# Two RMS norms moved into the projections ahead of them, with six product banks instead of eight in the mixer's

**Trace summary.** The page is one execution under the profiler, slowest core; times in us unless marked ns, Lnnn a source line. Parts: engine busy times, 40 slices in busy tenths (PEclk is TensorE's granted clock), DMA queues, the critical chain, the costliest instruction groups (busy, mean ns, idle before and its releaser), DMA issues. The chain is left out here.

```text
span 3100.7 us, 37094 instructions
## 1 busy us (share of the span) xinstructions
PE 2657.7 (86%) x13026; PEld 2120.0 (68%) x13026; DVE 1507.1 (49%) x2598; ACT 1175.8 (38%) x1674; POOL 591.6 (19%) x452
## 2 busy tenths in 40 slices
PE   4999699989639999999729999688897978899996
PEld 3887666669627777777617887477797865555586
DVE  4442711122349999999561240566532024555522
ACT  5222411111127777777441251232323134344431
POOL 0000000000024444444401270223210000022120
PEclk8999899999659999999959999899998989999998
DMA  3110211111149999999563491667631212000121
GB/s 93 34 48 21 49 41 41 34 56 54 64 145 380 352 345 349 350 350 358 188 205 111 125 285 45 169 148 160 135 106 30 80 43 41 8 12 15 42 93 62
DMA packets 270046, 408.21 MB, mean 132 GB/s; under 512 B 93051, under 2 KB 186875, under 8 KB 269788
## 3 DMA queue, kind: packets, MB, share of 16 engines
q1 hardware_dynamic: 237200, 334.50, 33.4%
q0 software_dynamic: 21296, 54.63, 5.7%
q10 hardware_dynamic: 11420, 17.32, 1.9%
HBM read 354.88 MB, written 66.49 MB: 136 GB/s over the span
## 5 line engine op out<-in xcount | busy, mean ns | idle before, releaser
L157 DVE TENSOR_TENSOR moe_wg_low<-moe_wg_raw,moe_wg_high 128x1024 fp32r<-128x1024 f32 x128 | 261.2, 2098 | 33.8 <-ACT moe_wg_high L1403 33.7
L3146 ACT ACTIVATE lattn_pT<-ps 128x512 f32<-128x512 f32 (+1 forms) x160 | 91.9, 575 | 185.3 <-PE ps L3089 184.3
L1306 POOL TENSOR_TENSOR moe_wd_low<-moe_wd_raw,moe_wd_high 128x1024 fp32r<-128x1024 f32 x64 | 153.6, 2428 | 6.3 <-ACT moe_wd_high L1403 5.6
L1082 POOL IOTA route_gi<- 128x4 f32 x1 | 0.1, 138 | 793.3 <-POOLq L124 793.3
L3103 PE MATMUL ps<-lattn_pT,c_v 128*65 128x512 f32 (+3 forms) x384 | 149.8, 485 | 0.0
L157 DVE TENSOR_TENSOR moe_wu_low<-moe_wu_raw,moe_wu_high 128x1024 fp32r<-128x1024 f32 x128 | 147.7, 1210 | 0.1
L150 PE MATMUL ps<-moe_wg_high,moe_xT 128*128 128x512 f32 x256 | 104.3, 407 | 41.7 <-DVE moe_xT L157 38.2
L150 PE MATMUL ps<-ab_h,abp_w 128*128 128x512 f32 x336 | 134.5, 400 | 3.5 <-DVE abp_w L157 3.5
L151 PE MATMUL ps<-ab_h,abp_w 128*128 128x512 f32 x336 | 134.0, 399 | 0.0
L152 PE MATMUL ps<-ab_h,abp_w 128*128 128x512 f32 x336 | 133.8, 398 | 0.0
L2341 PE MATMUL ps<-att_qx,att_kx 65*128 65x256 f32 (+1 forms) x512 | 113.7, 355 | 17.8 <-DVE att_sT L2536 17.8
(11 more groups left out here) (528 smaller groups left out, 7754.7 us busy)
## 6 DMA issues: line engine op xcount, KB each, us to landing
moe_wg_raw<-in_w_e_gate_dram SPq DMA_DIRECT2D x128, 512.0 KB, 7.5
moe_wu_raw<-in_w_e_up_dram SPq DMA_DIRECT2D x128, 512.0 KB, 6.8
moe_wd_raw<-in_w_e_down_dram SPq DMA_DIRECT2D x128, 512.0 KB
qk_parts<-abp_high POOLq DMA_DIRECT2D x58, 256.0 KB, 12.2
qk_parts<-abp_full POOLq DMA_DIRECT2D x58, 256.0 KB, 12.2
abp_raw<-in_ab_w_in_dram SPq DMA_DIRECT2D x22, 512.0 KB, 5.3
proj_w_raw<-in_w_in_dram SPq DMA_DIRECT2D x20, 512.0 KB, 4.0
merge_raw<-in_w_in_dram SPq DMA_DIRECT2D x16, 512.0 KB, 5.6
```

The lines of the kernel that those rows point to most:

```text
L157: return dve.tensor_tensor(low, x, high.bitcast(F32), ALU.subtract)
L1306: pool.tensor_tensor(wd[1][:, f, :], wd[2][:, f, :], wd[0][:, f, :].bitcast(F32), ALU.subtract).then_inc(d_split_pool, 1)
L3146: act.activation(pT[:, g % SUMS, 0:total], ps[:, 4 + g % 2, 0:total], ACT.Exp, scale=C_SCALE).then_inc(e_done, 1)
```

**Starting point.**

| | us |
|---|---|
| median of 3 runs | 3098.52 |
| lowest and highest run | 3097.82 to 3103.03 |
| profiled execution, its own time | 3102.41 |
| profiled execution, its span | 3100.7 |
| PE busy in the span | 2657.7 (86%) |
| DVE busy in the span | 1507.1 (49%) |
| ACT busy in the span | 1175.8 (38%) |

**Reference program.**

```python
x = x + (merged @ w_out)                    # mixer's output projection
h = x * rsqrt(mean(x * x) + EPS) * g_ffn    # norm: rows for the experts, and h turned for the routing
y = hier_moe(h, ...)                        # routing logits h @ w_rg, h @ w_re, then experts
...
x = x + (o * silu(z)) @ w_out_2             # last projection (latent attention)
out = x * rsqrt(mean(x * x) + EPS) * final_norm_2
```

**Modification.** Each of the two norms is moved into the last chunk of the projection ahead of it. At step s DVE adds tile s, makes the variance of tile s-1 and the row pass of tile s-2; in the mixer TensorE turns tile s-3 behind product s, and ScalarE and DVE each copy one half of it out. ScalarE calls a square root early (`norm_warm`), so that its table is loaded ahead of the norm. The gain is fetched behind the projection's weights. In the mixer the turned tiles take PSUM banks 6 and 7, so the products go round 6 banks instead of 8, and the normed rows go through a ring of 4 tiles, which the row pass of tile 4 re-enters when tiles 0 to 3 have been stored. The turned tile `hT` is now allocated around the projection.

```diff
+def norm_warm(act, K, N):
+    act.activation(N["warm"][:, :], K["ones"][:, 0:1], ACT.Sqrt)
+
+def norm_sum(act, K, N, t, scratch):
+    if t >= 2:
+        act.wait_ge(N["summed"], t - 1)
+    square_sum(act, K, t, scratch, N["summed"])
+
+def norm_var(dve, K, N, t):
+    dve.wait_ge(N["summed"], t + 1)
+    dve.tensor_scalar(N["var"][:, t:t + 1], K["ss"][:, t:t + 1], 1.0 / D, EPS, ALU.mult, ALU.add).then_inc(N["var_ready"], 1)
+
+def norm_std(act, N, t):
+    act.wait_ge(N["var_ready"], t + 1)
+    act.activation(N["std"][:, t:t + 1], N["var"][:, t:t + 1], ACT.Sqrt).then_inc(N["std_ready"], 1)
+
+def norm_row_tile(dve, K, N, t, out):
+    dve.wait_ge(N["std_ready"], t + 1)
+    dve.reciprocal(N["rs"][:, t:t + 1], N["std"][:, t:t + 1]).then_inc(N["rs_ready"], 1)
...
+    dve.wait_ge(N["rs_ready"], t + 1)
+    dve.scalar_tensor_tensor(out=out, in0=K["X"][:, t, :], scalar=N["rs"][:, t:t + 1], in1=N["grow"][:, :],
+                             op0=ALU.mult, op1=ALU.mult).then_inc(N["ready"], 1)
+
+def norm_turn(pe, K, N, t, h, banks):
+    for q in range(2):
+        v = 2 * t + q
+        if q == 0:
+            pe.wait_ge(N["ready"], t + 1)
+        if v >= len(banks):
+            pe.wait_ge(N["act_out"] if q == 0 else N["dve_out"], (v - len(banks)) // 2 + 1)
+        for j in range(4):
+            mm = pe.transpose(K["ps"][:, banks[v % len(banks)], j * P:(j + 1) * P], h[:, t % h.shape[1], (4 * q + j) * P:(4 * q + j + 1) * P], K["ident"][:, :])
+        mm.then_inc(N["turned"], 1)
...
-def project_add(nc, K, mT, w_out, tag, x_dram=None, over_x=False):
+def project_norm(nc, K, mT, w_out, x_dram, g, hT, h_dram, tag, room=None):
...
+        HELD = 4
+        h = sc.sb("h", [P, HELD, D]) if room is None else room
...
+        BANKS = 6
...
+                sp.dma_start(N2["grow"][:, :], g.partition_broadcast(P)).then_inc(N2["g_loaded"], 16)
+                for t in range(NT):
+                    sp.wait_ge(N2["ready"], t + 1)
+                    sp.dma_start(h_dram[t * P:(t + 1) * P, :], h[:, t % HELD, :]).then_inc(first_stored if t < NT - HELD else N2["stored"], 16)
+                sp.wait_ge(N2["stored"], 16 * HELD)
...
+                norm_warm(act, K, N2)
                 act.wait_ge(w_split, 2 * CHUNKS)
+                for s in range(NT + 3):
+                    if s < NT:
+                        act.wait_ge(out_sem, LAST + s + 1)
+                        norm_sum(act, K, N2, s, raw[:, s % 2, :, :].rearrange("p k n -> p (k n)"))
+                    if 0 <= s - 1 < NT:
+                        norm_std(act, N2, s - 1)
+                    if s >= 3:
+                        t = s - 3
+                        act.wait_ge(N2["turned"], 2 * t + 1)
+                        act.activation(hT[:, 0:4, t * P:(t + 1) * P], turned_tile(K, t, 0, (6, 7)), ACT.Copy).then_inc(N2["act_out"], 1)
...
+                    for s in range(NT + 3 if n == CHUNKS - 1 else NT):
+                        if s < NT:
+                            u = n * NT + s
+                            dve.wait_ge(done, u + 1)
+                            dve.tensor_tensor(X[:, s, n * N:(n + 1) * N], X[:, s, n * N:(n + 1) * N], ps[:, u % BANKS, 0:N], ALU.add).then_inc(out_sem, 1)
+                        if n == CHUNKS - 1:
+                            if 0 <= s - 1 < NT:
+                                norm_var(dve, K, N2, s - 1)
+                            if 0 <= s - 2 < NT:
+                                if s - 2 >= HELD:
+                                    dve.wait_ge(first_stored, 16 * (NT - HELD))
+                                    dve.wait_ge(N2["turned"], 2 * (s - 2 - HELD) + 2)
+                                norm_row_tile(dve, K, N2, s - 2, h[:, (s - 2) % HELD, :])
+                            if s >= 3:
+                                t = s - 3
+                                dve.wait_ge(N2["turned"], 2 * t + 2)
+                                dve.tensor_copy(hT[:, 4:8, t * P:(t + 1) * P], turned_tile(K, t, 1, (6, 7))).then_inc(N2["dve_out"], 1)
...
-                        if u >= 8:
-                            pe.wait_ge(out_sem, u - 7)
+                        if u >= BANKS:
+                            pe.wait_ge(out_sem, u - BANKS + 1)
...
+                        if n == CHUNKS - 1 and t >= 3:
+                            norm_turn(pe, K, N2, t - 3, h, (6, 7))
+                for t in range(NT - 3, NT):
+                    norm_turn(pe, K, N2, t, h, (6, 7))
...
 def add_out(dve, K, O, N=None):
...
+        if N is not None and n == OUT_CHUNKS - 1:
+            if t >= 1:
+                norm_var(dve, K, N, t - 1)
+            if t >= 2:
+                norm_row_tile(dve, K, N, t - 2, X[:, t - 2, :])
...
+    if N is not None:
+        norm_var(dve, K, N, NT - 1)
+        norm_row_tile(dve, K, N, NT - 2, X[:, NT - 2, :])
+        norm_row_tile(dve, K, N, NT - 1, X[:, NT - 1, :])
...
 def latent_attention(...)   # SyncE: the gain behind the weights, then each row tile's store
+                sp.dma_start(N["grow"][:, :], gain.partition_broadcast(P)).then_inc(N["g_loaded"], 16)
+                for t in range(NT):
+                    sp.wait_ge(N["ready"], t + 1)
+                    sp.dma_start(out_dram[t * P:(t + 1) * P, :], K["X"][:, t, :]).then_inc(N["stored"], 16)
...
-                square_sums_out(act, K, O)
+                norm_warm(act, K, N)
+                act.wait_ge(O["w_split"], 2 * OUT_CHUNKS)
+                for s in range(NT + 1):
+                    if s < NT:
+                        act.wait_ge(O["added"], (OUT_CHUNKS - 1) * NT + s + 1)
+                        norm_sum(act, K, N, s, O["raw"][:, s % 2, :, :].rearrange("p k n -> p (k n)"))
+                    if s >= 1:
+                        norm_std(act, N, s - 1)
...
-        project_add(nc, K, K["X"], A["w_out"][0], "wout", x_dram=A["x"][0], over_x=True)
...
-                norm_transpose(nc, K, A["g_ffn"][0], "n2", h_dram)
+                project_norm(nc, K, K["X"], A["w_out"][0], A["x"][0], A["g_ffn"][0], K["hT"], h_dram, "wout")
...
-        norm_rows(nc, K, A["final_norm_2"], "nout", out, last=True)
```

More of the change, by code:

```diff
@@ L225, in _, with row_norm, turned_tile, norm_transpose @@
                     square_sum(act, K, t, squares[:, t % 2, :], summed)
-def norm_transpose(nc, K, g, tag, h_dram=None, halves=None):
-    by_row = h_dram is not None
-    assert not (by_row and halves is not None)
+def row_norm(sc, grow):
+    N = {n: sc.sb("norm_" + n, [P, NT]) for n in ("var", "std", "rs")}
+    N.update({n: sc.sem("norm_" + n) for n in ("g_loaded", "summed", "var_ready", "std_ready", "rs_ready", "ready", "stored", "turned", "act_out", "dve_out")})
+    N["grow"], N["warm"] = grow, sc.sb("norm_warm", [P, 1])
+    return N
+def norm_warm(act, K, N):
[13 more added lines that the diff above has]
+    dve.reciprocal(N["rs"][:, t:t + 1], N["std"][:, t:t + 1]).then_inc(N["rs_ready"], 1)
+    if t == 0:
+        dve.wait_ge(N["g_loaded"], 16)
+    dve.wait_ge(N["rs_ready"], t + 1)
[11 more added lines that the diff above has]
+        mm.then_inc(N["turned"], 1)
+def turned_tile(K, t, q, banks):
+    return K["ps"][:, banks[(2 * t + q) % len(banks)], :].rearrange("p (k c) -> p k c", c=P)
+def norm_transpose(nc, K, g, tag, halves):
     X, ps, ident = K["X"], K["ps"], K["ident"]
-    hT = K["hT"] if halves is None else None
     with ExitStack() as ctx:
@@ L242, in norm_transpose @@
         h = sc.sb("h", [P, NT, D])
[L243 to L247, removed]
+        g_loaded, var_ready, std_ready, rs_ready, h_act, h_dve, turned, out_act, out_dve = [sc.sem(n) for n in
+            ("g_loaded", "var_ready", "std_ready", "rs_ready", "h_act", "h_dve", "turned", "out_act", "out_dve")]
         units = [(half, k) for half in range(NH) for k in range(KT)]
@@ L251, in _ @@
             def _(sp):
[L252 to L259, removed]
+                sp.dma_start(gcol[:, :], g.rearrange("(k p) -> p k", p=P)).then_inc(g_loaded, 16)
             @block.scalar
@@ L264, in _ @@
                 act.activation(std[:, :], var[:, :], ACT.Sqrt).then_inc(std_ready, 1)
[L265 to L268, removed]
+                act.wait_ge(rs_ready, 1)
+                for t in range(1, NT, 2):
+                    act.activation(h[:, t, :], X[:, t, :], ACT.Copy, scale=rs[:, t:t + 1]).then_inc(h_act, 1)
                 act.wait_ge(g_loaded, 16)
                 for u, (half, k) in enumerate(units):
[L271 to L278, removed]
+                    act.wait_ge(turned, u + 1)
+                    act.activation(halves[:, 0, k, half * HALF:(half + 1) * HALF], ps[:, u % 8, :], ACT.Copy,
+                                   scale=gcol[:, k:k + 1]).then_inc(out_act, 1)
             @block.vector
@@ L286, in _ @@
                 dve.wait_ge(g_loaded, 16)
[L287 to L292, removed]
-                for u, (half, k) in enumerate(units):
[L294 to L302, removed]
+                for t in range(0, NT, 2):
```

(64 more changed lines are left out.)

**Estimate beforehand.** The prediction took each of the two places to be bounded by a serial tail behind a projection that keeps TensorE full. Terms of -10 us at the end and +1.6 us in the mixer gave 3090.1 us, range 3085.5 to 3094.5.

**Effect.** Run time stayed within half a per cent, down by 0.49%.

| | before | after |
|---|---|---|
| median | 3098.63 us (5 runs, 3097.82 to 3103.03) | 3086.74 us (5 runs, 3079.88 to 3087.54) |
| ratio of the runs, 95% interval | | 0.9951 (0.9938 to 0.9965) |
| span of the profiled execution | 3100.7 us | 3081.5 us |
| last addition of the mixer's projection, start | 776.65 us | 787.63 us |
| routing's first issue | 798.10 us | 797.10 us |

The medians differ by 11.9 us; the ratio, applied to the median of before, says 15.2 us (10.8 to 19.2). The two profiled executions differ by 19.2 us, and that is three differences: 1.0 us up to the routing's first issue, 11.3 us behind the last addition (19.81 us from its start to the span's end before, 8.50 after), and 6.9 us in between, where both kernels run the same code (2282.79 and 2275.90 us from the routing's first issue to the start of the last addition).

A forecast was written before the change was run, and what follows sets the result against it.

The forecast's parts named there:

- Ten microseconds off the end's tail: Kernel's end: three row passes of about 1.6 us remain behind the last addition, last ending near 3086.4 us; 10 us less.
- From the mixer's last addition to the routing's first issue, 11.5 us in place of 21.0: Mixer's projection: three row passes, last turning and copy, and last store's exposed landing need about 11.5 us; counted as -9.5.
- The ring of four tiles for the normed rows makes row 4 wait 0.8 us for stores: Mixer's projection: the four-tile ring makes row 4 wait for stores, perhaps 0.8 us more.
- Four turnings of a row tile cost TensorE 3.5 us ahead of the last product: Mixer's projection: four turnings of 8 transposes enter TensorE's path ahead of the last product, 3.5 us more.
- Six product banks instead of eight cost 5.8 us of standing and 1 us of lower clock: Mixer's projection: TensorE stands about 5.8 us until the first addition, perhaps 1 us more at lower clock; together 6.8 us.
- The mixer's sum, +1.6 us: Mixer's projection: -9.5 for the tail, +3.5 turnings, +0.8 ring, +6.8 banks; about 1.6 us slower.

**Why the prediction was right on the direction and short on the size.**

The cause of the faster time is the norm at the kernel's end. With that part alone the kernel took 0.9951 of the time of before (0.9936 to 0.9966), as the whole change did, and the stretch from the last addition's start to the span's end fell from 19.8 to 8.4 us. With the norm in the same block but its row passes still behind the last addition this stretch was 16.85 us. So 8.4 us come from the passes between the additions. The other 3.0 us are 3.9 us up to the first pass, where the barrier, the table load and the wait for the gain's fetch lay, and 0.4 us behind the last one, less the 1.4 us by which the passes in one row take longer (every 1.39 us instead of 1.21).

The forecast was 3090.1 us, 8.5 under before. The median is 3086.74, within its range; the ratio puts the effect at 15.2 us and the time at 3083.4, below the range of 3085.5 to 3094.5.

- **Ten microseconds off the end's tail.** Right in mechanism, 1.3 us short: the three passes left follow each other by 1.39 to 1.46 us, not 1.6, and the stretch from the last pass to the span's end is 3.8 us for 4.2. The sum itself slipped by 0.3 us: three times 1.6 us behind the addition's end at 3081.31 us is 3086.1, not 3086.4. Measured: 11.3 us.
- **From the mixer's last addition to the routing's first issue, 11.5 us in place of 21.0. This step failed.** It took 9.05 us. The forecast laid the last store's landing behind everything; but the last turning and copy run while that store is under way. The store was issued at 793.6 us and landed 2.6 us later, the last copy ended at 795.59 in between, and the routing's first issue came 1.5 us behind this copy, where it was 0.7 us before. The tail shrank by 12.0 us, not 9.5.
- **The ring of four tiles for the normed rows makes row 4 wait 0.8 us for stores.** Missed: it waits 0.29 us, and DVE still had 0.88 us idle in front of the next addition, so nothing of it reaches the path.
- **Four turnings of a row tile cost TensorE 3.5 us ahead of the last product.** Right: the last four additions of the mixer's projection come every 3.74 us for 2.88.
- **Six product banks instead of eight cost 5.8 us of standing and 1 us of lower clock.** Right that they cost, and nearly so in the sum (7.5 us for 6.8), but the lower clock was priced too low: TensorE resumed 5.5 us later than the same product began before (706.81 us for 701.32; 4.6 us of this show as a wait), and then 24 matmuls took 5.2 us instead of 2.88 at a granted clock of 0.51, 2.3 us more. With eight banks in the first three chunks both costs are gone, the stretch from the mixer's first addition to the routing's first issue is 8.0 us shorter, and the kernel took 3077.32 us.
- **The mixer's sum, +1.6 us.** It is -1.0 us in the two profiles (11.0 us later at the last addition, 12.0 us less behind it): the wrong sign. The tail took 2.5 us less than forecast and the ring 0.8 us less, while the six banks took 0.7 us more.
- **What the forecast had no term for:** the 2280 us of unchanged code between. In eight profiles this stretch took 2275.75 to 2286.27 us whatever was edited; the whole change alone had 2275.90 us in one execution and 2286.27 in another. Of the 19.2 us between the two profiled executions, 6.9 lie there, and no run ties them to an edit. With the terms as measured the sum is 12.3 us, or 3086.3; the ratio's 3083.4 us lies 2.9 us lower still, and the cause of that stays open.

The early load of ScalarE's square-root table, alone in the kernel before, is worth nothing measurable (0.9995, 0.9984 to 1.0007): the row passes then waited for the gain's landing, 3.08 us in the mixer instead of 1.68.

**What to carry to other kernels.**

A norm behind a projection costs the tail that lies behind the last addition, so shift each row tile's pass into the gap between additions; as long as the adding engine still shows idle time in front of each addition, TensorE pays nothing for it. When a ring shrinks to make room, look for the place where it was filled ahead of a late consumer: here the full ring was needed in the first chunk only, and two banks taken everywhere for the last chunk's sake spent a gain of 7 to 8 us. Compare two profiles by stretches between fixed events, and run the unchanged stretch more than once before it is given a cause.

**What the runs showed of the hardware.**

A wait of 4.62 us in the middle of a projection was enough for the granted clock to fall to the lower of its two levels (1.2 GHz): 0.51 in the 5 us that followed, 1.00 in the next 5, with TensorE busy without a break through both. So this stall cost more than its own length, 2.3 us on top. At the start of the same projection the clock differed between two executions of one kernel: 0.50 and then 0.90 in the stretches from 682 to 687 and from 687 to 692 us, against 0.78 and then 1.00, with TensorE's first matmul at 682.11 and 681.09 us. The Trainium skill (TensorE: Matmul & The Clock Gate, Part 1) has it that the lower clock is the default and activity lifts it; the trace agrees (0.51, then 1.00).

The table load for the square root took 1.28 us in the kernel before, and the root started 1.30 us after the load's start. ScalarE's timeline:

```profile
3083.39 1.28 ACT L1013 ACT_TABLE_LOAD   x1 [0.90 <-PEq L124]
3084.69 0.21 ACT L1013 ACTIVATE nout_std<-nout_var 128x8 f32<-128x8 f32 x1
```

The Trainium skill (ScalarE: Activation LUTs, What ACT_TABLE_LOAD costs) gives the same 1283 ns, and about 1380 ns of draining beside it for every switch; the latter does not show here, where ScalarE stood idle ahead of the load, and the measurement decides.
